# Two-block transformer kernel on one core: the next branch's first gate columns projected ahead of each branch, softmax scaling placed behind the turning, output norms a step later

## The diff under test

Plan: each branch but the last is preceded by the first gate unit (two products) of the next branch, with the branch's 8 sigmoids put beside them; the weight stream's order follows. The filler runs behind every second branch product in all branches and is not held. The order of slots for a softmax item becomes scores, (apply of k-2), turn of k-1, and then a new slot, "scale", which on VectorE does what the scores slot did behind the exponential. The norms of the differential attention are put a step later. A first square of the rope moves ahead of the mla pipeline, and two pauses of the filler are placed differently. In the stick sums the high and the low part alternate.

```diff
     def fill(self):
-        if self.filler is not None and not self.hold and next(self.filler, "end") == "end":
+        if self.filler is not None and next(self.filler, "end") == "end":
             self.filler = None
...
             if 1 <= k <= len(items):
                 self.put(f"{name}_turn", layer, k - 1, *items[k - 1])
+            if k < len(items):
+                self.put(f"{name}_scale", layer, k, *items[k])
             yield
...
         for branch in range(3):
-            for n in range(4):
-                self.project(("gate", layer, branch, n), u + n, act, "gate", [2 * n, 2 * n + 1], stage=stage)
-            u += 4
+            for n in range(4) if branch == 0 else range(1, 4):
+                self.project(("gate", layer, branch, n), u, act, "gate", [2 * n, 2 * n + 1], stage=stage)
+                u += 1
             while self.finished <= branch:
                 self.fill()
             self.flush()
             for k in range(2):
                 self.put("sigmoid2", layer, branch, k)
-            self.hold = True
-            done = 2
+            if branch < 2:
+
+                for c, ks in enumerate((range(2, 5), range(5, KC))):
+                    p = Product(("gate", layer, branch + 1, 0, c), u, act, "gate", c=c, arg=c, stage=stage)
+                    for k in ks:
+                        self.put("sigmoid2", layer, branch, k)
+                    if c:
+                        self.put("tables")
+                    self.product(p, (c,), (), ends=c == 1)
+                u += 1
+                self.fill()
             for n in range(2):
                 self.flush()
                 for c in range(4):
                     k = 4 * n + c
                     p = Product(("branch", layer, branch, k), u + n, ("o", layer, branch), "branch", c=c, kcs=4, arg=(branch, k))
-                    until = {0: 4, 1: 6, 2: KC}.get(k, done)
-                    for j in range(done, until):
+                    for j in {0: (2, 3), 1: (4, 5), 2: (6, 7)}.get(k, ()) if branch == 2 else ():
                         self.put("sigmoid2", layer, branch, j)
-                    done = until
-                    if k == 2:
+                    if branch == 2 and k == 2:
                         self.put("tables")
-                        self.hold = False
                     self.product(p, {0: (0,), 1: (1,)}.get(c, ()), [("mix", layer, k)] if branch == 2 else (), ends=c == 3)
-                    if k in ((3, 4, 5, 7), (3, 5, 7), (5, 7))[branch]:
+                    if k % 2:
                         self.fill()
...
         self.put("clear_keys", layer, "mla")
+        self.put("rope_square", layer, "diff", 0)
         items = [(None, 2)] if first_query(layer) == 0 else []
         items += [(g, t) for g in range(4) for t in (1, 0)]
-        yield from self.pipeline("mla", layer, items)
+        yield from self.pipeline("mla", layer, items, {len(items): ()} if first_query(layer) else {})
         self.finished = 1
 
-        self.put("rope_square", layer, "diff", 0)
-        yield
...
                 if t == 0:
-                    waiting.append(g)
+                    waiting.append((g, k))
             if 1 <= k <= len(items):
                 self.put("diff_turn", layer, k - 1, *items[k - 1])
+            if k < len(items):
+                self.put("diff_scale", layer, k, *items[k])
             yield
-            if waiting:
+            if waiting and (k - waiting[0][1] or k == len(items) + 1):
                 while self.o_busy:
                     yield
-                self.put("diff_norm", layer, waiting.pop(0))
+                self.put("diff_norm", layer, waiting.pop(0)[0])
+        if first_query(layer):
+            yield
         while waiting:
-            self.put("diff_norm", layer, waiting.pop(0))
+            self.put("diff_norm", layer, waiting.pop(0)[0])
...
+def gates_place(m, branch, k):
+
+    return m.tmp[:, k, :] if branch == 1 and k < 2 else m.gate2[:, k, :]
...
             z = ps[:, SB_ + half, :]
-            for sp in (m.sp_hi, m.sp_lo):
-                s0, s1 = sp[:, half, :SEQ], sp[:, half, SEQ:384]
-                add(z[:, :SEQ], m.suffix_r[:, :], s0)
-                add(z[:, SEQ:384], m.suffix_r[:, :], s1)
-                add(z[:, 128:SEQ], m.minus_r[:, :], s1)
+            for out, ones, cols in ((slice(0, SEQ), m.suffix_r, slice(0, SEQ)), (slice(SEQ, 384), m.suffix_r, slice(SEQ, 384)),
+                                    (slice(128, SEQ), m.minus_r, slice(SEQ, 384))):
+                for sp in (m.sp_hi, m.sp_lo):
+                    add(z[:, out], ones[:, :], sp[:, half, cols])
...
     def softmax_scores(name, layer, k, g, t):
...
+        rows, seen = TILES2[t][1], sum(TILES2[t])
+        negated = m.small2[:rows, k % 2, 0, :2]
+        nc.vector.reduce_max(negated, ps[:rows, SB_:SB_ + 2, :seen], AX, negate=True).then_inc(*s.maxed(event))
+
+    def softmax_scale(name, layer, k, g, t):
+        e, _, _, width = softmax_memory(m, name)
+        event = (name, layer, k)
+        if width == 1:
+            yield from vec.wait_ge(s.small_v, ("neg_lam", layer))
+        yield from vec.wait_ge(s.exped, event)
...
         rows, seen = TILES2[t][1], sum(TILES2[t])
         ev = e[:rows, k % 2, :, :seen]
-        negated, sums, f = (m.small2[:rows, k % 2, c, :2] for c in range(3))
-        nc.vector.reduce_max(negated, ps[:rows, SB_:SB_ + 2, :seen], AX, negate=True).then_inc(*s.maxed(event))
-        yield from vec.wait_ge(s.exped, event)
+        sums, f = (m.small2[:rows, k % 2, c, :2] for c in (1, 2))
         nc.vector.reciprocal(f, sums).then_inc(*vec.stepped())
```

More of the change, by code:

```diff
@@ L436, in __init__ @@
     def __init__(self):
-        self.slots, self.later, self.filler, self.hold = [], [], None, False
+        self.slots, self.later, self.filler = [], [], None
         self.next_unit, self.next_bank, self.in_bank = 0, 0, {}
@@ L1407, in stick_sums @@
             z = ps[:META, TB_ + half, :]
[L1408 to L1411, removed]
+            for first, cols in ((META, slice(0, SEQ)), (META + 128, slice(SEQ, 384))):
+                for sp in (m.sp_hi, m.sp_lo):
+                    add(z[:, first:TOK2], m.minus_r[:, :META], sp[:, half, cols])
         for half in range(2):
@@ L1454, in tensor_program @@
             yield from do[kind](*of)
-        elif name in ("mla", "diff"):
+        elif name in ("mla", "diff") and step != "scale":
             yield from {"scores": softmax_scores, "turn": softmax_turn, "apply": softmax_apply}[step](name, *of)
@@ L1892, in sigmoid2 @@
     def sigmoid2(layer, branch, k):
-        v, bias = m.gate2[:, k, first_query(layer):], m.param(layer, "gate_b")[:, KC * branch + k:KC * branch + k + 1]
+        v, bias = gates_place(m, branch, k)[:, first_query(layer):], m.param(layer, "gate_b")[:, KC * branch + k:KC * branch + k + 1]
         yield from act.wait_ge(s.evac_v, ("gate", layer, branch, k // 2, k % 2))
@@ L2034, in evac @@
             yield from vec.wait_ge(s.rs_made, p.stage)
-            if branch == 2:
+            if branch == 2 and k >= 2:
                 yield from vec.wait_ge(s.mixed, (layer, 1, k))
-            tt(m.gate2[:, k, TOK2 - nt:], out, rs, ALU.mult).then_inc(*s.evac_v(p.key))
+            tt(gates_place(m, branch, k)[:, TOK2 - nt:], out, rs, ALU.mult).then_inc(*s.evac_v(p.key))
         elif p.evac == "branch":
@@ L2041, in evac @@
             yield from vec.wait_ge(s.sigmoid, (layer, branch, k))
-            gate = m.gate2[:, k, TOK2 - nt:]
+            gate = gates_place(m, branch, k)[:, TOK2 - nt:]
             merged = m.merged[:, k, TOK2 - nt:]
@@ L2103, in nsa_scores @@
         event, e = ("nsa", layer, n), m.e1[:, n % 2, :]
-        negated, sums, f = (m.small1[:, n % 2, a, :] for a in range(3))
+        negated = m.small1[:, n % 2, 0, :]
         yield from vec.wait_ge(s.scored, event)
@@ L2109, in nsa_scores @@
             neg = m.const("cmp_neg")[:, 16 * t:16 * t + 16].unsqueeze(1).unsqueeze(1).to_broadcast([128, 2, 4, 16])
-            ok = m.const("cmp_01")[:, 16 * t:16 * t + 16].unsqueeze(1).to_broadcast([128, 8, 16])
             over = lambda z: z.unsqueeze(2).to_broadcast([128, 8, 16])
@@ L2120, in nsa_scores, with nsa_scale @@
             tt(ev, ev, over(negated), ALU.add).then_inc(*s.maxed(event))
-            yield from vec.wait_ge(s.exped, event)
+            return
+        seen, heads = 128 * (t + 1), 8 // (t + 1)
+        scores = ps[:, SB_:SB_ + 2, :].rearrange("p b c -> p (b c)").rearrange("p (j l) -> p j l", j=heads)
+        nc.vector.reduce_max(negated[:, :heads], scores, AX, negate=True).then_inc(*s.maxed(event))
+    def nsa_scale(layer, n, kind, t, br, pair):
+        event, e = ("nsa", layer, n), m.e1[:, n % 2, :]
+        sums, f = (m.small1[:, n % 2, a, :] for a in (1, 2))
+        yield from vec.wait_ge(s.exped, event)
+        if kind == "cmp":
+            ev = e[:, :128].rearrange("p (h n) -> p h n", h=8)
```

(30 more changed lines are left out.)

## The program it belongs to

```python
# first block, one layer
y_a = nsa_mixer(q_a, kc, vc, ks_, vs_, kw, vw, g_nsa, ...) @ w_up_nsa[i]
y_b = retention(rq, rk, rv, rg) @ w_up_ret[i]
mix = sigmoid(merge_a) * y_a + sigmoid(merge_b) * y_b
x = x + mix @ w_out[i]
x = x + square(relu(rmsnorm(x, norm_mlp[i]) @ w_ff1[i])) @ w_ff2[i]
...
# second block, one layer
proj = rmsnorm(h_res, ln1_g[layer]) @ w_in[layer]
...
out_a = softmax_attention(q, k, v_mla)                 # "mla", 8 heads
out_b = stick_breaking_attention(sb_q, sb_k, sb_v)     # "stick", 8 heads
out_c = rmsnorm(differential_attention(q1, q2, k1, k2, dv, lam))   # "diff", 4 heads
gates = sigmoid(gate_logits + gate_b[layer])           # 3 branches x 1024
merged = gates[0] * (out_a @ wb_a.T) + gates[1] * (out_b @ wb_b.T) + gates[2] * (out_c @ wb_c.T)
h_res = h_res + merged @ w_out[layer]
h_res = h_res + square(relu(rmsnorm(h_res, ln2_g[layer]) @ w_ff1[layer])) @ w_ff2[layer]
```

## Where the time went without the edit

| what | value |
|---|---|
| median of 3 runs | 1918.24 us (1917.71 to 1918.69) |
| profiled execution, its own time | 1912.48 us |
| its span in the trace | 1911.1 us |
| TensorE busy | 1856.2 us, 97% of the span |
| VectorE busy | 1224.2 us, 64% |
| ScalarE busy | 1034.0 us, 54% |
| granted TensorE clock, mean | 0.998 |

### Its profile

One profiled execution on the slowest core, in us unless ns is written; L12 is line 12 of the kernel. 1 busy time (PEld: TensorE's weight loads), 2 busy tenths in 40 slices (PEclk: granted clock), 3 DMA queues, 4 the chain that ended last, 5 costly groups with the idle time before them and its releaser, 6 DMA issues.

```text
span 1911.1 us, 35923 instructions
## 1 busy us (share of the span) xinstructions
PE 1856.2 (97%) x15266; PEld 1768.1 (93%) x15266; DVE 1224.2 (64%) x1951; ACT 1034.0 (54%) x1842; POOL 57.2 (3%) x53
## 2 busy tenths in 40 slices
PE   7999999999999999999999999999999998899999
PEld 7879999998979999999998878999999987799999
DVE  5765876557775866457666477765456665777643
ACT  5455565446455665355645656654346456566542
POOL 0020000000020000000000000000000000000000
PEclk9999999999999999999999999999999999999999
DMA  9434455556424555444332233444444322345543
GB/s 339 152 110 152 159 203 205 192 199 227 151 93 155 192 185 218 177 177 155 132 111 90 87 111 136 174 177 177 172 161 153 111 100 78 111 155 180 196 177 133
DMA packets 46095, 303.95 MB, mean 159 GB/s; under 512 B 6384, under 2 KB 9200, under 8 KB 9712
## 3 DMA queue, kind: packets, MB, share of 16 engines
q1 hardware_dynamic: 43568, 291.23, 42.1%
q10 hardware_dynamic: 2368, 10.43, 1.4%
HBM read 300.03 MB, written 1.05 MB: 158 GB/s over the span
## 4 chain that ended last, share of the span: by engine, by line
PE 74%; DVE 13%; ACT 7%; issue 4%; DMA 1%; ACTq 0%; SPq 0%; DVEq 0%
PE ps L995 65%; DVE units_lo L1928 5%; ACT units_hi L1508 2%; PE ps L1393 2%; DMA raw_units<-in_stream 1%; ACT e L1666 1%; PE ps L1261 1%; PE ps L1267 1%; ACT e L1819 1%; PE ps L1361 1%; PE ps L1308 1%; DVE sums L1939 1%; PE ps L1333 1%; DVE merge L2027 0%; DVE small L2140 0%
## 5 line engine op out<-in xcount | busy, mean ns | idle before, releaser
L1928 DVE TENSOR_TENSOR units_lo<-raw_units,units_hi 128x1024 fp32r<-128x1024 f32 (+2 forms) x548 | 661.7, 1220 | 107.2 <-ACT units_hi L1508 106.0
L1508 ACT ACTIVATE units_hi<-raw_units 128x1024 fp32r<-128x1024 f32 (+2 forms) x548 | 557.6, 1040 | 142.3 <-PE ps L995 130.6
L995 PE MATMUL ps<-h_hi,units_hi 128*128 128x256 f32 (+1 forms) x2512 | 392.5, 289 | 16.7 <-ACT units_hi L1508 11.2
L995 PE MATMUL ps<-h_hi,units_lo 128*128 128x256 f32 (+1 forms) x2512 | 378.1, 283 | 3.7 <-DVE units_lo L1928 3.4
L995 PE MATMUL ps<-h_lo,units_hi 128*128 128x256 f32 (+1 forms) x2512 | 375.7, 283 | 1.1 <-POOL h_lo L2452 1.1
L995 PEld LDWEIGHTS ps<-h_hi,units_hi 128*128 128x128 f32 x2512 | 334.0, 188 | 30.8 <-ACT units_hi L1508 11.5
L995 PEld LDWEIGHTS ps<-h_hi,units_lo 128*128 128x128 f32 x2512 | 332.7, 188 | 6.4 <-DVE units_lo L1928 5.9
L995 PEld LDWEIGHTS ps<-h_lo,units_hi 128*128 128x128 f32 x2512 | 332.1, 188 | 1.7 <-POOL h_lo L2452 1.5
L995 PE MATMUL ps<-ff_hi,units_hi 128*128 128x256 f32 (+1 forms) x1024 | 141.0, 280 | 0.0
L995 PE MATMUL ps<-ff_hi,units_lo 128*128 128x256 f32 (+1 forms) x1024 | 141.0, 280 | 0.0
L995 PE MATMUL ps<-ff_lo,units_hi 128*128 128x256 f32 (+1 forms) x1024 | 141.0, 280 | 0.0
(11 more groups left out here) (396 smaller groups left out, 2273.7 us busy)
## 6 DMA issues: line engine op xcount, KB each, us to landing
raw_units<-in_stream SPq DMA_DIRECT2D x274, 1024.0 KB, 4.8
w_k<-in_w ACTq DMA_DIRECT2D x4, 1024.0 KB, 6.6
w_v<-in_w ACTq DMA_DIRECT2D x4, 1024.0 KB, 8.1
consts<-in_consts SPq DMA_DIRECT2D x1, 1072.0 KB, 7.8
x_res<-in_x SPq DMA_DIRECT2D x2, 512.0 KB, 5.5
out_x<-x_res SPq DMA_DIRECT2D x8, 128.0 KB, 5.3
consts<-in_consts ACTq DMA_DIRECT2D x1, 928.0 KB, 7.9
merge<-merge ACTq DMA_DIRECT2D x8, 68.2 KB, 2.3
```

Source lines behind the costliest of these rows:

```text
L995: i = matmul(out, stationary, moving, start=start and at == 0, stop=stop and at == len(passes) - 1, skip_group_check=True)
L1508: i = activation(m.hi[:, slot, cols], m.raw[:, u % NRAW, cols], ACT.Copy)
L1928: i = tt(m.lo[:, slot, cols], m.raw[:, u % NRAW, cols], m.hi[:, slot, cols].bitcast(F32), ALU.subtract)
```

## Timing with the edit

Run time stayed within half a per cent, down by 0.48%.

The changed kernel took 1910.46 us (median of 7 runs, 1905.95 to 1912.25) against 1918.24 us before (7 runs): a ratio of 0.9952, 95% interval 0.9938 to 0.9966, or 7.8 us by the medians. Its profiled execution took 1906.35 us against 1912.48 us before.

A forecast was written before the change was run, and what follows sets the result against it. The prediction took TensorE, busy 97% of the span, as the bound, so only its waits could shrink: 8 + 3 - 2 = 9 us, from 1918.2 to 1909 us, with a range of 1901 to 1917 us.

The forecast's parts named there:

- The turned copies: TensorE's waits for VectorE's copy of a turned softmax item, behind the next item's exponential and scaling: 8 of 11.0 us gone.
- The entry into the branches: Products waiting 3.9 us for gates multiplied, 1.8 us for a gate evacuated; gate products cover the sigmoids, 3 us gone.
- The stick's low part: Largest wait, 7.2 us, ahead of all the stick sums in either order; filler spacing may help or hurt, counted zero.
- New waits: Waits of TensorE that the new order itself makes: 2 us taken off the gain.
- The way to the other side: Second block's 34 softmax items: transposes wait 0.55 us each, 18.7 us lost, kernel 1926 us; slower by over 0.2%: 0.08.

## Review

### Why the time came near the prediction, though two terms of its sum were wrong

The prediction was 1909 us, made of 8 us gained where TensorE waits for VectorE to copy a transposed (turned) softmax item, 3 us at the entry into the second block's branches, and 2 us lost to new waits. Measured were 1910.46 us against 1918.24 us.

The main cause of the outcome is the scaling placed behind the copy of the turned item. With that alone, in both blocks (and the alternating stick sums), the kernel took 1910.08 us, ratio 0.9965 (0.9951 to 0.9978), 7.6 us faster than before; with it in the first block's attention alone, and nothing else changed, 1913.78 us, ratio 0.9978 (0.9968 to 0.9988). The alternating sums were not tried by themselves; the wait at their start was 7.3 us with them and 7.2 us before.

- *The turned copies: 8 of 11.0 us gone.* Right in mechanism and in size. TensorE's waits for turned items fell from 11.0 to 1.9 us, 9.1 us gone: the scaling order alone brought them to 4.7 us, and the rest went in kernels that also have the norms a step later and the moved pauses. In one item of the first block VectorE had stood 2.00 us waiting for the exponential with a copy next in its order, and the copy now fills that time. The Trainium skill, page "PSUM — Partial Sum Buffer", section "Engine vs sequencer instructions", says that VectorE's queue is strict FIFO; the trace of the kernel before agrees, with the copy starting only behind the scaling, at 121.55 us. In the profiled executions 2.9 and 2.0 us of the 6.2 us lie in the first block's two stretches, though the prediction gave that block only 3.1 of the 11.0 us of waits. By the medians it is about half: 4.4 us with the first block's scaling alone, 4.7 us with all but it. In the second block new waits took much of the gain back.
- *The entry into the branches: 3 of 5.7 us gone.* This step failed. The two waits that it names did fall from 5.7 to 2.6 us, but the wait for the first branch's evacuation rose from 0.9 to 6.9 us. With the gates ahead alone the kernel took 1916.33 us against 1917.67 us, ratio 0.9997 (0.9987 to 1.0007), and without them the rest of the change took 1906.84 us, ratio 0.9943 (0.9926 to 0.9959), with the two named waits at 1.8 us. So no gain of the gates ahead is shown, and on top of the rest they may lose some 3 us, which the overlapping intervals don't settle. The prediction took the sigmoids as what the branch waits for. It waits for an item of the second branch's attention, the stick item: its chain of seven ScalarE and five VectorE operations runs from 1051.6 to 1058.1 us in the first layer of the second block, and VectorE comes to the branch's first evacuation only behind it and a split of weights, at 1059.1 us. The end of it on VectorE:

```profile
1057.12 0.94 DVE L2411 TENSOR_TENSOR sp_lo<-sp,sp_hi 128x768 fp32r<-128x768 f32 x1
1057.98 1.21 DVE L1942 TENSOR_TENSOR units_lo<-raw_units,units_hi 128x1024 fp32r<-128x1024 f32 x1
1059.12 0.77 DVE L2058 TENSOR_TENSOR mq_or_merged<-gate,ps 128x272 f32<-128x272 f32 x2
```

  TensorE had done three products of about 1.5 us each, and the fourth waited 3.35 us for a free accumulator bank. In the next layer the same exchange shows plainly: there the stick sums waited 3.58 us before, and the branch's product waits 3.58 us after. Moving the VectorE part of that chain one step later took this wait away and made the sums wait 20.8 us in its profiled run of 1917.76 us; its median was 1926.31 us.
- *The stick's low part: counted zero.* It was the largest wait that the change touches; one of 11.2 us for the first weights at the start of the kernel is longer and stays. The row of the stick's part fell from 7.2 to 3.2 us, 4.0 us that the prediction did not count, but it was largely exchanged for the wait for the branch's evacuation, which rose by 6.0 us.
- *New waits: 2 us.* Too small: besides those 6.0 us, the scores waited 7.1 us for an exponential, 0.9 us before. In the longest of these waits, 1.87 us, VectorE is never idle from 1119.58 us to the maximum that the exponential needs, which starts at 1123.49 us. VectorE's timeline there:

```profile
1119.58 1.22 DVE L1942 TENSOR_TENSOR units_lo<-raw_units,units_hi 128x1024 fp32r<-128x1024 f32 x1
1120.71 0.43 DVE L2058 TENSOR_TENSOR tmp<-tmp,ps 128x272 f32<-128x272 f32 x1
1121.17 0.44 DVE L2061 TENSOR_TENSOR mq_or_merged<-mq_or_merged,tmp 128x272 f32<-128x272 f32 x1
1121.54 0.43 DVE L2058 TENSOR_TENSOR tmp<-tmp,ps 128x272 f32<-128x272 f32 x1
1122.00 0.44 DVE L2061 TENSOR_TENSOR mq_or_merged<-mq_or_merged,tmp 128x272 f32<-128x272 f32 x1
1122.36 1.22 DVE L1942 TENSOR_TENSOR units_lo<-raw_units,units_hi 128x1024 fp32r<-128x1024 f32 x1
1123.49 0.72 DVE L2319 TENSOR_REDUCE small<-ps 128x2 f32<-128x544 f32 x1
```

  These rows hold what two branch products of 1.5 us bring VectorE, two operations of 0.43 and 0.44 us each, and two splits of weights of 1.22 us; the filler's maximum queues behind them. With the gates put back this wait was 3.2 us, with the gates ahead alone 3.3 us, and with the scaling alone 0.7 us. That the filler steps beside the branch products cause it is read from the trace, not tried by itself.
- *The way to the other side: transposes that wait for the later scaling, 18.7 us.* It hardly came: no row of the matmuls' waits shows a transpose waiting for a scaled item, and the transposes' weight loads waited for one twice, 0.4 us in all.

So the sum came near in part by luck. In the rows of TensorE's waits its terms are 9.1 us for the turned copies, 3.1 us at the entry, 4.0 us for the stick's low part and 12.2 us lost to new waits: 4.0 us, not 9. TensorE's idle time in the four stretches from the start of a layer's attention part to its output product fell by 5.7 us, the medians by 7.8 us; what made the rest is open. Without the gates ahead the kernel took 1906.84 us and with the scaling alone 1910.08 us, so the later norms, the pauses and the moved rope square may be worth some 3 us, but the intervals of the two ratios overlap, and these parts were not tried apart.

### What to carry to other kernels

When an in-order engine waits for another engine in the middle of a step, look for work of an earlier step that is ready and stands behind the wait: putting it in front, by itself, brought waits of 11.0 us down to 4.7 us here, and with the stick sums alternating too the kernel was 7.6 us faster. Before covering a wait with more work, find the longest chain that ends there; a cover ahead of the wrong producer only gives the wait another name. And read a change made of several parts part by part: here one part gave no gain that the runs show, in a sum that came out near the measured time.

### What the runs showed of the hardware

The scatter between runs of one kernel goes with the clock that TensorE was granted. With all but the gates ahead, six runs took from 1901.74 us, at a mean granted clock of 0.996, to 1913.69 us, at 0.990. The granted clock has only two levels in these rows, and the two stretches at the lower one that are shown here come with long waits of TensorE. In the changed kernel it follows the 3.35 us wait of the branch (the columns are those of the stretches above: length, busy us and instructions of TensorE, its weight loads, VectorE, ScalarE and GpSimdE, granted clock, DMA share, GB/s):

```profile
1059.50:1062.70 3.20, 3.11 (x14) 3.11 (x15) 3.00 (x5) 0.00 (x0) 0.00 (x0) 0.50 0.71 246
1063.00:1073.00 10.00, 10.00 (x84) 7.88 (x84) 2.61 (x5) 4.68 (x7) 0.00 (x0) 1.00 0.32 121
```

With all but the gates ahead, with a wait of nearly the same size, 3.42 us, whose end the row takes in, the low level (1.2 of 2.4 GHz) lasted over four times as long:

```profile
1058.80:1072.30 13.50, 12.55 (x56) 10.38 (x58) 4.51 (x7) 3.07 (x4) 0.00 (x0) 0.50 0.05 7
```

In the changed kernel, groups of four matmuls of 128x272 start 0.91 us apart in the stretch at the low level (1060.66 and 1061.57 us) and 0.50 us apart ahead of the wait (1052.08 and 1052.58 us). The Trainium skill, page "TensorE: Matmul & The Clock Gate", Part 1, says that the gate passes either 4 or 8 of 8 pulses; these rows agree, with 0.50 and 1.00. It also says that how many matmuls run at the low level at the start of one kernel varies from run to run; the six runs above, whose mean clock lies between 0.990 and 0.996, show a variation from run to run too, over the whole kernel.

So the profiled span of one execution ranks kernels badly here: with all but the gates ahead it was 1912.2 us, longer than the whole change's 1904.9 us, while the median is shorter. TensorE's idle time by stretch did not follow the medians everywhere either: with all but the first block's scaling it fell by only 0.7 us over the four stretches, from 50.9 to 50.2 us, where the median fell by 4.7 us.
